# Layer 0 input projection: query and key columns as two sets of seven half-depth products

## The edit

Blocks 0 and 1 form one pair and blocks 3 and 4 the other. For a pair, the left operand is a 2x2 arrangement (row tile by half of the depth) and the right operand one too (half of the depth by block). The four outputs (tile by block) are formed from seven products of half depth, four calls of 128x512 each, in place of eight. The products need sums of left parts (four, `h_sum`) and of right parts (four a pair, 128x2048 each: two on VectorE, two on GpSimd), and the outputs are mixed from the products by six additions a pair on VectorE. The left sums add two row tiles, so `hT` is normalised ahead: a product of `ones` and a diagonal of the root scale puts the scale into PSUM, and VectorE multiplies `hT` by it into `hTn`. Block 2 (values) is now first in the order, then the two pairs, then block 5. Loads: block 2, x tile 1, both pairs at once (4 MB each, into places of their own), the small tensors, then expert weights and block 5 with waits on products. Some semaphores are merged; nothing else of the computation changes.

```diff
         kv_up_raw = weights[:, DN_AT, 0:P * NH1]
+        w_pair = [weights[:, at, :].rearrange("p (n c f) -> p n c f", n=2, c=C) for at in (0, 2)]
+        w_sum = [[weights[:, 1, 2048 * i:2048 * i + 2048] for i in range(4)],
+                 [stream_raw[1][:, 0:2048], stream_raw[1][:, 2048:4096], weights[:, 1, 0:2048], weights[:, 1, 2048:4096]]]
+        w_sum = [[s.rearrange("p (c f) -> p c f", c=C // 2) for s in pair] for pair in w_sum]
+        p1_sb, mixed, whole = ([stream_raw[0][:, 1536 * i + 512 * k:1536 * i + 512 * k + 512] for i in range(2)]
+                               for k in range(3))
+        hTn = weights[:, 4, 6144:8192].rearrange("p (c s) -> p c s", c=C)
         qT0 = qk_raw[:, 0:8 * S].rearrange("p (b s) -> p b s", b=8)
         kP0 = qk_raw[:, 8 * S:24 * S].rearrange("p (b r s) -> p b r s", b=8, r=2)
...
+        h_sum = [lat[:, 0:512], lat[:, 512:1024], vh[:, 0, 512:1024], vh[:, 1, 512:1024]]
+        h_sum = [s.rearrange("p (c s) -> p c s", c=C // 2) for s in h_sum]
+        diag = [scr[:, 2048 + P * t:2048 + P * t + P] for t in range(T)]
         small_room = room[:, 2 * P * KEPT + D:]
...
-            if i - 2 in rope_items:
-                proj0.append(("T", rope_items.index(i - 2)))
-
+        PAIRS = [(0, 1), (3, 4)]
+        PRODUCTS = [1, 2, 6, 5, 7, 3, 4]
+        P_BANK = {1: 5, 2: 6, 6: 5, 5: 7, 7: 4, 3: 7, 4: 4}
+        LEFT = {1: ("x", 0, 0), 2: ("x", 0, 1), 3: ("sum", 4), 4: ("x", 1, 1), 5: ("sum", 1), 6: ("sum", 2), 7: ("sum", 3)}
+        RIGHT = {1: ("w", 0, 0), 2: ("w", 1, 0), 3: ("w", 1, 1), 4: ("sum", 4), 5: ("sum", 1), 6: ("sum", 2), 7: ("sum", 3)}
+        rope_items = [it for n, m in PAIRS for it in ((n, 0), (m, 1), (m, 0), (n, 1))]
+        made = ["scale0", "v0", "scale1", "v1"] + [(i, k) for i in range(2) for k in PRODUCTS] + ["v2", "v3"]
+        proj0 = [("P", (0, k)) for k in PRODUCTS] + [("P", (1, k)) for k in PRODUCTS]
+        for r, after in enumerate([(0, 7), (0, 4), (1, 1), (1, 2), (1, 7), (1, 4)]):
+            proj0.insert(proj0.index(("P", after)) + 1, ("T", r))
         proj0 += [("T", 6), ("v", range(0, 4)), ("T", 7)]
+        def made_by(what):
+            return made.index(what) + 1
...
             sp.dma_start(xs[:, 0, :], x_dram[:, 0, :]).then_inc(x_loaded[0], 16)
-            for n in range(DH):
-                if n >= 2:
-                    sp.wait_ge(z_ready, 2 * (n - 1))
-                if n == 0:
-                    for h in range(4):
-                        sp.dma_start(w_in_sb[0][:, 2 * h:2 * h + 2, :], w_in[:, 2 * h:2 * h + 2, 0:512]
-                                     ).then_inc(w_in_first[h], 16)
-                    sp.dma_start(xs[:, 1, :], x_dram[:, 1, :]).then_inc(x_loaded[1], 16)
-                else:
-                    load_stream(n % 2, w_in_sb[n % 2], w_in[:, :, 512 * n:512 * n + 512])
-                if n == 1:
-                    load_smalls()
-                    load_gu(0, 0, 0, 0, (0,))
-                if n == 2:
-                    load_gu(0, 0, 0, 0, (1,))
-                if n == 3:
-                    load_gu(0, 0, 1, 0, (0,))
-                if n == 4:
-                    load_gu(0, 0, 1, 0, (1,))
-            sp.wait_ge(z_ready, 2 * 5)
+            def load_w_pair(i):
+                for k, n in enumerate(PAIRS[i]):
+                    load_stream(i, w_pair[i][:, k], w_in[:, :, 512 * n:512 * n + 512])
+            for h in range(4):
+                sp.dma_start(w_in_sb[0][:, 2 * h:2 * h + 2, :], w_in[:, 2 * h:2 * h + 2, 1024:1536]
+                             ).then_inc(w_in_first[h], 16)
+            sp.dma_start(xs[:, 1, :], x_dram[:, 1, :]).then_inc(x_loaded[1], 16)
+            load_w_pair(0)
+            load_w_pair(1)
+            load_smalls()
+            sp.wait_ge(z_ready, made_by((0, 4)))
+            load_gu(0, 0, 0, 0)
+            sp.wait_ge(z_ready, made_by((1, 5)))
+            sp.wait_ge(w_sum_pool, 4)
+            load_stream(1, w_in_sb[1], w_in[:, :, 512 * (DH - 1):512 * DH])
+            sp.wait_ge(z_ready, made_by((1, 4)))
+            load_gu(0, 0, 1, 0)
+            sp.wait_ge(mixed_ready, mixes(1, 6))
+            sp.wait_ge(z_roped, 8)
             load_w_out(0, ev_w_out, 0, 0)
             load_down(0, 0)
-            sp.wait_ge(z_ready, 2 * 6)
+            sp.wait_ge(z_ready, made_by("v3"))
             load_w_out(0, ev_w_out, 1, 1)
...
+            def weight_sums(i):
+                pool.wait_ge(stream_loaded[i], 32)
+                if i:
+                    pool.wait_ge(z_ready, made_by((0, 5)))
+                    pool.wait_ge(w_sum_pool, 2)
+                g.tensor_tensor(w_sum[i][2], w_pair[i][:, 1, 4:8], w_pair[i][:, 1, 0:4], ALU.subtract
+                                ).then_inc(w_sum_pool, 1)
+                pool.wait_ge(w_sum_dve, 2 * i + 2)
+                g.tensor_tensor(w_sum[i][3], w_pair[i][:, 0, 4:8], w_sum[i][1], ALU.subtract).then_inc(w_sum_pool, 1)
+            weight_sums(0)
+            weight_sums(1)
...
             def project0():
-                w = [s.rearrange("p (c n) -> p c n", c=C) for s in stream_raw]
+                w = stream_raw[0].rearrange("p (c n) -> p c n", c=C)
+                transpose_x(0, 0)
+                for t in range(T):
+                    pe.wait_ge(hT_ready, 2 * t + 2)
+                    for c in range(C):
+                        if t == 0 and c % 2 == 0:
+                            pe.wait_ge(w_in_first[c // 2], 16)
+                        if c == 6:
+                            scale_row(t)
+                        if t == 0 and c == 6:
+                            transpose_x(0, 1)
+                        m = mm(ps[6 + t][:, :], hT[:, c, P * t:P * t + P], w[:, c, :],
+                               start=(c == 0), stop=(c == C - 1), skip_group_check=True)
+                    m.then_inc(z_ready, 1)
                 for what, i in proj0:
-                    if what == "z":
-                        n, t = divmod(i, T)
-                        if t == 0 and n >= 1:
-                            pe.wait_ge(stream_loaded[n % 2], 16 * ((n + 1) // 2))
-                        if i == 0:
-                            transpose_x(0, 0)
-                        if n == 0:
-                            pe.wait_ge(hT_ready, 2 * t + 2)
-                        if i >= 4 and i - 4 in rope_items:
-                            pe.wait_ge(z_roped, rope_items.index(i - 4) + 1)
-                        elif i >= 4:
-                            pe.wait_ge(v_ready, v_items.index(i - 4) + 1)
-                        for c in range(C):
-                            if i == 0 and c % 2 == 0:
-                                pe.wait_ge(w_in_first[c // 2], 16)
-                            if i == 0 and c == 6:
-                                transpose_x(0, 1)
-                            m = mm(ps[4 + i % 4][:, :], hT[:, c, P * t:P * t + P], w[n % 2][:, c, :],
-                                   start=(c == 0), stop=(c == C - 1), skip_group_check=True)
-                        m.then_inc(z_ready, 1)
+                    if what == "P":
+                        strassen_product(*i)
                     elif what == "v":
                         pe.wait_ge(stream_loaded[1], 16 * 3)
                         value_products(i)
@@ -655,11 +685,55 @@
                         pe.wait_ge(z_roped, i + 1)
                         if i >= 2:
                             pe.wait_ge(qk_evac, i - 1)
-                        else:
-                            pe.wait_ge(hT_ready, 4)
                         for j in range(4):
                             m = tr(ps[i % 2][:, P * j:P * j + P], rot[i % 2][:, P * j:P * j + P], ident[:, :])
                         m.then_inc(zrT_ready, 1)
+            def scale_row(t):
+                if t == 0:
+                    pe.wait_ge(mask_ready, 1)
+                pe.wait_ge(left_ready, 2 * t + 1)
+                mm(ps[4][:, P * t:P * t + P], ones, diag[t], start=True, stop=True).then_inc(z_ready, 1)
+            def strassen_product(i, k):
+                if k in (1, 2):
+                    pe.wait_ge(stream_loaded[i], 32)
+                    pe.wait_ge(left_ready, 2)
+                if k in (5, 6):
+                    pe.wait_ge(w_sum_dve, 2 * i + (1 if k == 5 else 2))
+                if k in (7, 4):
+                    pe.wait_ge(w_sum_pool, 2 * i + (1 if k == 7 else 2))
+                pe.wait_ge(left_ready, 4 if k == 4 else 4 + LEFT[k][1] if LEFT[k][0] == "sum" else 2)
+                if (i, k) == (0, 2):
+                    pe.wait_ge(v_ready, 1)
+                if (i, k) == (0, 5):
+                    pe.wait_ge(v_ready, 2)
+                if k == 6:
+                    pe.wait_ge(p1_copied, i + 1)
+                if k == 3:
+                    pe.wait_ge(mixed_ready, mixes(i, 3))
+                if k == 4:
+                    pe.wait_ge(mixed_ready, mixes(i, 4))
+                if i:
+                    freed = {1: 2, 2: 1, 5: 5, 7: 6}
+                    if k in freed:
```

(210 more changed lines are left out.)

## The computation

```python
def rms_norm(x, g):
    xf = x.astype(jnp.float32)
    y = xf * lax.rsqrt(jnp.mean(xf * xf, axis=-1, keepdims=True) + NORM_EPS)
    return (y * g.astype(jnp.float32)).astype(x.dtype)
...
for layer in range(DEPTH):
    h = rms_norm(x, attn_norm[layer])
    if layer % 2 == 0:
        x = x + even_mixer(h, ev_w_in[j], ...)     # z = h @ w_in; split; rotary on q and k; two attentions; @ w_out
    else:
        x = x + mla_mixer(h, od_w_in[j], ...)
    x = x + hier_moe(rms_norm(x, ffn_norm[layer]), ...)   # 32 experts, top 2
return rms_norm(x, final_norm)
```

## Baseline

| | |
|---|---|
| time, median of 3 | 689.83 us (688.93 to 691.09) |
| the profiled execution's own time | 691.03 us |
| its span | 689.3 us |
| PE busy | 614.4 us (89%) |
| DVE busy | 190.0 us (28%) |
| ACT busy | 171.4 us (25%) |
| POOL busy | 12.9 us (2%) |
| DMA | 230.42 MB, mean 334 GB/s |
| chain that ended last | PE 62%, DMA 28% of the span |

### Profiler output for the unedited kernel

How to read it: one execution, slowest core, us unless ns; L and a number is a source line. 1 busy time by engine, 2 the same in 40 slices (tenths; PEclk the granted TensorE clock), 3 DMA queues, 4 the chain that set the end, 5 groups by cost and what they waited for, 6 DMA issues and landing times.

```text
span 689.3 us, 9442 instructions
## 1 busy us (share of the span) xinstructions
PE 614.4 (89%) x3448; PEld 296.3 (43%) x3448; DVE 190.0 (28%) x708; ACT 171.4 (25%) x450; POOL 12.9 (2%) x27
## 2 busy tenths in 40 slices
PE   6999998999969668599899999999999696789895
PEld 3444466455414224144424766465244141344431
DVE  1312257134112111012123676152212121111222
ACT  3011166334111011011114776263111110111113
POOL 3000000000000000000000200000000000000000
PEclk9999999999979898899999999999999897989999
DMA  9796573519999999999998993544999999999993
GB/s 318 234 383 251 193 293 127 241 46 388 370 421 419 423 420 421 422 419 422 420 389 199 423 413 106 240 191 176 303 413 408 414 422 422 422 419 421 419 402 139
DMA packets 67067, 230.42 MB, mean 334 GB/s; under 512 B 25296, under 2 KB 25296, under 8 KB 45904
## 3 DMA queue, kind: packets, MB, share of 16 engines
q1 hardware_dynamic: 66208, 229.74, 84.6%
q10 hardware_dynamic: 816, 0.11, 0.1%
HBM read 228.78 MB, written 1.05 MB: 333 GB/s over the span
## 4 chain that ended last, share of the span: by engine, by line
PE 62%; DMA 28%; SPq 3%; DVE 3%; ACT 2%; issue 2%; ACTq 0%; DVEq 0%
DMA weights<-in_moe_w_down 21%; PE ps L956 11%; PE ps L648 10%; PE ps L749 8%; PE ps L934 7%; DMA xs<-in_moe_w_down 6%; PE ps L920 4%; PE ps L962 4%; SPq L384 2%; PE ps L668 2%; PE ps L839 2%; PE ps L699 2%; PE ps L698 1%; PE ps L625 1%; PE ps L741 1%
## 5 line engine op out<-in xcount | busy, mean ns | idle before, releaser
L934 PE MATMUL ps<-weights,scr 128*32 128x512 f32 x1088 | 120.3, 594 | 4.0 <-DMA weights<-in_moe_w_up 4.0
L956 PE MATMUL ps<-weights,scr 128*32 128x512 f32 x480 | 78.9, 694 | 42.8 <-DMA weights<-in_moe_w_down 28.6
L648 PE MATMUL ps<-weights,room 128*128 128x512 f32 x160 | 72.1, 608 | 0.8 <-DVE room L1357 0.8
L920 PEld LDWEIGHTS ps<-scr,vh 128*128 128x128 f32 x544 | 63.1, 192 | 9.4 <-issue 6.1
L934 PEld LDWEIGHTS ps<-weights,scr 128*32 128x32 f32 x1088 | 33.8, 110 | 77.2 <-issue 75.4
L962 PE MATMUL ps<-scr 128*128 128x512 f32 x136 | 63.4, 607 | 2.7 <-DVE scr L1599 1.6
L920 PE MATMUL ps<-scr,vh 128*128 128x128 f32 x544 | 63.9, 276 | 1.4 <-DVE scr L1562 0.8
L749 PE MATMUL ps<-weights,room 128*128 128x512 f32 x128 | 59.3, 594 | 0.0
L956 PEld LDWEIGHTS ps<-weights,scr 128*32 128x32 f32 x480 | 16.1, 120 | 81.9 <-issue 74.7
L648 PEld LDWEIGHTS ps<-weights,room 128*128 128x128 f32 x160 | 30.6, 195 | 37.5 <-issue 36.1
L1222 ACT ACTIVATE scr<-ps,gcol 128x128 f32<-128x128 f32 x68 | 19.4, 368 | 95.5 <-PE ps L920 95.5
(11 more groups left out here) (228 smaller groups left out, 636.5 us busy)
## 6 DMA issues: line engine op xcount, KB each, us to landing
weights<-in_moe_w_gate SPq DMA_DIRECT2D x56, 1024.0 KB, 14.3
weights<-in_moe_w_up SPq DMA_DIRECT2D x56, 1024.0 KB, 16.7
weights<-in_moe_w_down SPq DMA_DIRECT2D x48, 1024.0 KB, 16.7
weights<-in_ev_w_in SPq DMA_DIRECT2D x5, 2048.0 KB, 10.3
weights<-in_moe_w_down SPq DMA_DIRECT2D x16, 512.0 KB, 14.6
weights<-in_ev_w_out SPq DMA_DIRECT2D x2, 2048.0 KB, 8.1
xs<-in_moe_w_down SPq DMA_DIRECT2D x4, 1024.0 KB, 17.0
weights<-in_moe_w_gate SPq DMA_DIRECT2D x16, 256.0 KB, 6.3
```

The source lines that it names most:

```text
L648: m = mm(ps[4 + i % 4][:, :], hT[:, c, P * t:P * t + P], w[n % 2][:, c, :], start=(c == 0), stop=(c == C - 1), skip_group_check=True)
L920: m = mm(ps[4 + c // 4][:, P * (c % 4):P * (c % 4) + P], hp[:, t, P * c:P * c + P], pick[:, t].rearrange("p e s -> p (e s)"), start=(t == ...
L934: m = mm(ps[6][SLOTS * e:SLOTS * e + SLOTS, :], xgT[:, c, SLOTS * e:SLOTS * e + SLOTS], w_gu[:, GU_AT[half][e // 2], e % 2, :, c, :], star ...
L956: m = mm(ps[4 + n][SLOTS * e:SLOTS * e + SLOTS, :], hidT[:, c, SLOTS * e:SLOTS * e + SLOTS], dn[e][c][n], start=(c == 0), stop=(c == FC - 1))
```

## Measured

The kernel now needs 0.55% more time.

| | before | after |
|---|---|---|
| median | 691.12 us (688.92 to 694.52, 10 runs) | 694.75 us (692.02 to 698.10, 10 runs) |
| profiled execution's own time | 691.03 us | 697.85 us |
| span | 689.3 us | 696.1 us |

Ratio to the kernel before: 1.0055, 95% interval 1.0035 to 1.0075. The change makes the kernel slower by 3.6 us, where 5 us faster was forecast. The profiled execution after is 3.1 us above its median, so the spans differ by more than the medians do.

A forecast was written before the change was run, and what follows sets the result against it. The prediction took TensorE to bound the projection. Its terms: 689.8 us, less 6.9 for fewer calls, plus 0.4 for scale products and 1.5 for first-pair stalls, about 684.8 us; range 682.2 to 688.2.

The forecast's parts named there:

- TensorE bounds the projection, and eight calls fewer are 6.9 us on the path: Projection: TensorE always busy from 22.4 to 45 us; 56 calls for 64, at about 0.86 us each, save 6.9 us.
- The scale products at 0.4 us and the load of the first pair at about 24 us: Projection's start: two added 128-column products cost about 0.4 us; the first pair's 4 MB land as TensorE leaves the value block.
- The charge of 0.5 to 1 us for that load: Start of the first pair: a TensorE stall for its load, as large as that for VectorE, 0.5 to 1 us.
- VectorE has some 23 us more to do, and it fits: Projection: sums, mixes and normalised tiles add some 23 us to VectorE, which idled 49.8 us there, so they fit.
- 0.5 to 1 us for TensorE's waits for VectorE: Start of the first pair: VectorE's 7.2 us of work against 6.9 us of products needing no sum stalls TensorE 0.5 to 1 us.
- GpSimd has 14 us for a sum of 5 us, so it is off the path: First pair: GpSimd needs some 5 us for each weight sum and has 14 us.
- The rival on the slow side: 2048-column sums: GpSimd and VectorE double each other's time, first pair waits some 8 us, about 691.5 us; slower 0.07.
- The end of the projection is level: Projection's end: the last rotation hides behind the block 5 products, so nothing is gained or lost there.
- The late expert loads: Attention: expert loads come later but still in time, as DMA was busy for only 0.39 of attention.

## Review

### Why the prediction was wrong

**The main cause.** GpSimd and VectorE shut each other out. Each of the four 128x2048 sums on GpSimd (4.50 us undisturbed) caught one VectorE operation of two SBUF inputs and held it until GpSimd was done: 0.69, 0.68, 0.42 and 0.69 us became 3.77, 5.00, 4.64 and 4.50 us, 15.4 us in all. VectorE was busy for 35.45 of the 35.8 us from the landing of the first pair to the transposes of its second rotated item, and TensorE waited for it. With the same GpSimd sums cut into pieces of 256 columns the kernel took 686.26 us, and with all sums on VectorE 687.18 us, against 694.75 us for the change and 690.92 us for the kernel before beside these runs. So the scheme itself is worth 3.7 to 4.7 us, and handing half of its weight sums to GpSimd as whole operations costs 7.6 to 8.5 us. Of this cost, 6.0 and 6.7 us lie in the profiled executions between the scheme's first product and attention (63.5 us for the change, 57.5 us with all sums on VectorE, 56.8 us in pieces).

**TensorE bounds the projection, and eight calls fewer are 6.9 us on the path: right in size, as long as VectorE keeps up.** 144 product instructions came in place of 160. The time from the first product of the scheme to attention was to be, by the prediction's terms, about 61.9 - 6.9 + 1.5 = 56.5 us, where 61.9 us is the same distance in the kernel before (85.99 - 24.1, from block 1's start). With the sums in pieces it was 81.45 - 24.67 = 56.8 us, 5.1 us less than before; the 1.8 us short of 6.9 us are waits and restarts of TensorE, 1.2 us of them named in that run. With the change as it was, it was 63.5 us. The 0.86 us a call does not follow from the row that it was drawn from, though: 60 instructions in 22.6 us are 0.75 us a pair, because the 60 include short transposes. The weight loads of the product follow each other every 0.43 us in the kernel before, and that gives 0.86 us.

**The scale products at 0.4 us and the load of the first pair at about 24 us: right.** The two scale products (two instructions each) take 0.22 us of TensorE's time each, and the first pair was there at 22.7 us, ahead of TensorE, which left the value block at 25.4 us. The charge of 0.5 to 1 us for that load was not needed.

**VectorE has some 23 us more to do, and it fits: the step that failed.** The work was counted well: a weight sum took 2.29 us (2.3 said), a normalised tile 1.21 (1.2), a mix 0.67 to 0.69 (0.7). Each was priced from a row in which VectorE ran alone, and was put beside a GpSimd that ran sums at the same time. VectorE's busy time rose by 37.4 us and not 23. The sum had 0.5 to 1 us for TensorE's waits for VectorE; they were 5.3 us. The first, ahead of the first product that needs a sum of VectorE's, was 0.4 us and came near what was said by luck: a left sum held for 3.1 us lay ahead of it, and without holds there was no such wait, neither in pieces nor with all sums on VectorE. The two of 1.9 and 3.0 us further on had no place in the sum.

**GpSimd has 14 us for a sum of 5 us, so it is off the path: half right.** A sum took 4.5 to 6.6 us and TensorE never waited for one. What it did to its neighbour was left out of the sum. The Trainium skill, "SBUF — State Buffer", section "SBUF: two separate sides", states this: the port pair that VectorE and GpSimd share is "an **exclusive lock**, not a bandwidth split", taken for a whole instruction by whichever starts first, and a VectorE operation with two SBUF inputs needs it. The traces here agree on every point: held to the end of GpSimd's operation (5.00 us for 0.68), GpSimd held in its turn (6.62 us for 4.50), and no hold with an operand in PSUM (1.21 us for 1024 columns beside a running sum, 1.22 us with GpSimd idle).

**The rival on the slow side: near in kind, wrong in price and in odds.** It said that the two engines slow each other down to twice their time on the large sums and that the first pair waits some 8 us, giving 691.5 us; "slower" had 0.07 in all. The cost is not a doubling, and it did not fall on VectorE's large sums (2.28 to 2.29 us each): it is the rest of GpSimd's operation, up to 4.3 us on one of 0.68 us, so it depends on the length of GpSimd's operation and not on that of VectorE's. The plan put two-input operations of both engines into the same 35 us, so the case deserved more than that.

**The end of the projection is level: right.** From the second item's transposes at 58.4 us to 84.2 us TensorE was busy for 25.80 of 25.80 us, the last rotation hidden behind the block 5 products.

**The clock.** The waits let it fall: six instructions ran at 0.86 us instead of 0.43 us, with a granted clock of 0.58 in that stretch, most of it at the lower level, 1.2 GHz. That looks like 2.6 us of cost and is none: with products without use in those waits the six ran at full pace, and the kernel took 695.57 us. TensorE had a wait for VectorE ahead of it in any case.

**The late expert loads: right.** They were issued later, DMA had room in attention (busy for 0.59 of the stretch 89 to 158 us), and the distance of 3.0 us between the two kernels stayed the same from the first product of attention to the loads at its end. Of these 3.0 us, some 0.8 us are TensorE's longer slow start in the profiled execution after, which is not shown to be the change's. The last 0.6 us between the medians are not placed; executions of one kernel differ by more.

### What to carry to other kernels

Before work is given to GpSimd as the idle engine, look at what VectorE does in the same stretch: if both read two inputs from SBUF, a VectorE operation pays the rest of GpSimd's. If it must be so, cut GpSimd's operations short (pieces of 256 columns made holds of 3.1 to 4.3 us ones of 0.5 us, worth 8.5 us here), or keep the work on VectorE (worth 7.6 us here). VectorE operations with one operand in PSUM were not held; moving an operand there for this purpose was not tried. In a trace, a held operation shows as busy and leaves no idle time: compare its duration with that of the same operation elsewhere.

### What the runs showed that was not expected

- Short operations of the two engines take turns. With GpSimd's sums in pieces of 256 columns, nearly every VectorE operation of two SBUF inputs took 0.4 to 0.5 us more, about one piece, and GpSimd's eight pieces took 7.4 to 11.5 us in place of 4.5 us while VectorE ran almost without a break.
- A small GpSimd operation holds too: beside one of 128x288 (1.12 us) behind the fourth sum, a rotation operation of 0.68 us took 1.15 us.
- A clock that falls in a wait need not cost anything: 2.6 us of slower products lay wholly in time in which VectorE was the one behind.
- The start of the kernel differs between the profiled executions. The step of the product instructions from 0.86 to 0.43 us each came at 10.6 us with all sums on VectorE, at 11.65 us in the kernel before and at 13.2 us after the change. TensorE had done the same up to there; what sets the moment was not tried, and with one profile of each kernel it is open whether it goes with the kernel or with the execution.
